# Rotary halves exchanged on VectorE by a shuffle within 32 partitions, in place of swap products on TensorE

## What was changed

The rotary dimensions are laid out anew on the host (columns of the weights, the cached keys, the tables of sine and cosine, and the rotary keys that are handed out), so that a pair lies 16 partitions apart within one block of 32 partitions. VectorE's `stream_shuffle` then exchanges them within each such block. The nine products with `swap` go, and with them the four copies on GpSimd that made `swap`; `query_turned` and `keys_turned` begin with a shuffle, and TensorE does the queries of all pairs one behind the other.

```diff
-        swap = work[:, 6, 0:P]
+        TURN16 = [(i + 16) % 32 for i in range(32)]
...
-            for z in range(4):
-                pool.tensor_copy(swap[:, 32 * z:32 * z + 32], ident[:, 32 * (z ^ 1):32 * (z ^ 1) + 32]).then_inc(swap_done, 1)
...
             def keys_turned():
 
-                dve.wait_ge(krswap_done, 1)
+                dve.wait_ge(krsin_done, 1)
+                dve.wait_ge(acc_done, ACC0[NQ["lat"]] + KL)
+                dve.stream_shuffle(ps[:, 5, 0:T], Ra, TURN16).then_inc(krturn_done, 1)
+                dve.wait_ge(krturn_done, 1)
                 dve.wait_ge(psum_read, QA_N)
                 dve.tensor_tensor(ps[:, 5, 0:T], ps[:, 5, 0:T], tt[:, 0, :], ALU.add).then_inc(krsum_done, 1)
...
             def query_turned(p):
 
+                dve.wait_ge(rope_sin, p + 1)
+                if p == 0:
+                    dve.wait_ge(psum_read, QA_N)
+                elif p == 1:
+                    dve.wait_ge(krlo_done, 1)
+                    kr_ready(dve)
+                else:
+                    dve.wait_ge(qrlo_done, 2 * p - 2)
+                dve.stream_shuffle(turned_bank(p), tt[:, 1 + p % 2, :], TURN16).then_inc(rope_turned, 1)
                 dve.wait_ge(rope_cos, p + 1)
-                dve.wait_ge(rope_swap, p + 1)
+                dve.wait_ge(rope_turned, p + 1)
                 dve.tensor_tensor(turned_bank(p), turned_bank(p), sq[:, p % 2, :], ALU.add).then_inc(qr_done, 1)
...
-            def query_swap(p):
-
-                pe.wait_ge(rope_sin, p + 1)
-                if p == 0:
-                    pe.wait_ge(psum_read, QA_N)
-                elif p == 1:
-                    pe.wait_ge(krlo_done, 1)
-                    kr_ready(pe)
-                else:
-                    pe.wait_ge(qrlo_done, 2 * p - 2)
-                pe.matmul(turned_bank(p), swap, tt[:, 1 + p % 2, :], start=True, stop=True).then_inc(rope_swap, 1)
...
             queries(0)
             pe.wait_ge(cqs_done, KQ)
             norm_sum("lat")
-            pe.wait_ge(krsin_done, 1)
-            pe.wait_ge(swap_done, 4)
-            pe.matmul(ps[:, 5, 0:T], swap, Ra, start=True, stop=True).then_inc(krswap_done, 1)
-            queries(1)
-            for p in range(2, PAIRS, 2):
-                query_swap(p - 2)
-                query_swap(p - 1)
+            for p in range(1, PAIRS):
                 queries(p)
-                queries(p + 1)
-            query_swap(PAIRS - 2)
-            query_swap(PAIRS - 1)
...
+    rope_order = np.arange(ROPE).reshape(2, 2, 16).transpose(1, 0, 2).reshape(ROPE)
...
+    w_uq = np.concatenate([w_uq[..., :NOPE], w_uq[..., NOPE:][..., rope_order]], axis=-1)
...
-        "cosT": np.concatenate([cos] * 4),
-        "sinT": np.concatenate([sin, -sin] * 2),
+        "cosT": np.concatenate([np.concatenate([cos, cos])[rope_order]] * 2),
+        "sinT": np.concatenate([np.concatenate([sin, -sin])[rope_order]] * 2),
```

More of the change, by code:

```diff
@@ L274, in build @@
         silu_done, act_done, ahi_done, alo_done = map(sem, ("silu_done", "act_done", "ahi_done", "alo_done"))
-        swap_done, cqr_done, lat_done, cqs_done, cqhi_done, cqlo_done, krs_done, krsin_done, krswap_done, krsum_done, kr_done, krhi_done, krlo_done = map(
-            sem, ("swap_done", "cqr_done", "lat_done", "cqs_done", "cqhi_done", "cqlo_done", "krs_done", "krsin_done", "krswap_done", "krsum_done", "kr_done", "krhi_done",
+        cqr_done, lat_done, cqs_done, cqhi_done, cqlo_done, krs_done, krsin_done, krturn_done, krsum_done, kr_done, krhi_done, krlo_done = map(
+            sem, ("cqr_done", "lat_done", "cqs_done", "cqhi_done", "cqlo_done", "krs_done", "krsin_done", "krturn_done", "krsum_done", "kr_done", "krhi_done",
                   "krlo_done"))
@@ L280, in build @@
             sem, ("gqs_done", "c_done", "ct_done", "cthi_done", "ctlo_done", "zero_done"))
-        q_done, qnhi_done, qlow_done, rope_cos, rope_sin, rope_swap, qr_done, qrhi_done, qrlo_done = map(
-            sem, ("q_done", "qnhi_done", "qlow_done", "rope_cos", "rope_sin", "rope_swap", "qr_done", "qrhi_done", "qrlo_done"))
+        q_done, qnhi_done, qlow_done, rope_cos, rope_sin, rope_turned, qr_done, qrhi_done, qrlo_done = map(
+            sem, ("q_done", "qnhi_done", "qlow_done", "rope_cos", "rope_sin", "rope_turned", "qr_done", "qrhi_done", "qrlo_done"))
         qns_done, qrs_done, qsr_done, ql_done, qla_done, qlb_done, qlt_done, qsla_done, qslb_done = map(
@@ L1218, in query_rope @@
                 if p > 1:
-                    dve.wait_ge(rope_swap, p - 1)
+                    dve.wait_ge(rope_turned, p - 1)
                     dve.wait_ge(qr_done, p - 1)
@@ L2022 @@
     parts.append(_slabs(x["w_dq"][0], 1))
-    parts.append(_slabs(np.concatenate([x["w_dkv"], x["w_dkv"][:, LAT:]], axis=1), 1))
+    rope_order = np.arange(ROPE).reshape(2, 2, 16).transpose(1, 0, 2).reshape(ROPE)
+    w_kr = x["w_dkv"][:, LAT:][:, rope_order]
+    parts.append(_slabs(np.concatenate([x["w_dkv"][:, :LAT], w_kr, w_kr], axis=1), 1))
     w_uq = x["w_uq"][0].reshape(KQ, P, H, NOPE + ROPE)
+    w_uq = np.concatenate([w_uq[..., :NOPE], w_uq[..., NOPE:][..., rope_order]], axis=-1)
     blocks = []
@@ L2065 @@
             [x["cache_kv_latent"].reshape(PHYS, P, KL, P).transpose(0, 3, 2, 1).reshape(PHYS, P, LAT),
-             x["cache_k_rope"].reshape(PHYS, 2, P // 2, ROPE).transpose(0, 1, 3, 2).reshape(PHYS, P, ROPE),
+             x["cache_k_rope"][..., rope_order].reshape(PHYS, 2, P // 2, ROPE).transpose(0, 1, 3, 2).reshape(PHYS, P, ROPE),
              x["cache_kv_latent"]], axis=-1),
@@ L2083 @@
     ys, c, v = tokens(r["ys_out"]), tokens(r["c_out"]), tokens(r["v_out"])
-    krot = np.ascontiguousarray(r["kr_out"].T)
+    krot = np.ascontiguousarray(r["kr_out"][np.argsort(rope_order)].T)
     return (y[None], ys[:, None], c[:NP_][None], krot[:NP_][None], c[NP_:][:, None], krot[NP_:][:, None],
```

## What the kernel has to compute

```python
def rope(x, pos):
    ...
    x1, x2 = jnp.split(x.astype(jnp.float32), 2, axis=-1)
    return jnp.concatenate([x1 * cos - x2 * sin, x2 * cos + x1 * sin], axis=-1).astype(x.dtype)

def mla_query(hn, w_dq, q_norm, w_uq, w_uk, pos):
    cq = rmsnorm(hn @ w_dq, q_norm)
    q = (cq @ w_uq).reshape(B, L, N_HEADS, QK_NOPE_DIM + QK_ROPE_DIM)
    q_nope, q_rope = q[..., :QK_NOPE_DIM], q[..., QK_NOPE_DIM:]
    q_rope = rope(q_rope, pos)
    ...
```

## Baseline

| | before |
|---|---|
| time, median of 3 runs | 732.77 us (732.61 to 734.72) |
| time of the profiled execution | 733.22 us |
| its span | 731.5 us |
| TensorE busy | 724.8 us (99%) |
| VectorE busy | 310.3 us (42%) |
| ScalarE busy | 409.7 us (56%) |
| GpSimd busy | 536.5 us (73%) |
| TensorE's share of the chain that ended last | 98% |
| granted TensorE clock, mean | 0.999 |

### Its profile

How to read it: one execution, slowest core, us unless ns; L and a number is a source line. 1 busy time by engine, 2 the same in 40 slices (tenths; PEclk the granted TensorE clock), 3 DMA queues, 4 the chain that set the end, 5 groups by cost and what they waited for, 6 DMA issues and landing times.

```text
span 731.5 us, 16665 instructions
## 1 busy us (share of the span) xinstructions
PE 724.8 (99%) x6251; PEld 708.3 (97%) x6251; DVE 310.3 (42%) x775; ACT 409.7 (56%) x751; POOL 536.5 (73%) x256
## 2 busy tenths in 40 slices
PE   9999999999999999999999999999999999999997
PEld 8999999999999999999999888799999999999997
DVE  7536986233333222232588776753233332321101
ACT  7977555465444444555677566665564444444543
POOL 6895778869878888888868122149878888888892
PEclk9999999999999999999999999999999999999999
DMA  7764445657777755666575899326546555555641
GB/s 268 266 199 151 133 159 179 197 173 226 242 230 233 245 174 177 199 202 203 173 258 193 274 328 367 128 71 215 177 151 198 181 190 176 191 178 188 199 161 60
DMA packets 44874, 144.68 MB, mean 198 GB/s; under 512 B 5666, under 2 KB 6050, under 8 KB 44562
## 3 DMA queue, kind: packets, MB, share of 16 engines
q1 hardware_dynamic: 44498, 143.47, 59.4%
q0 software_dynamic: 176, 0.44, 0.2%
q10 hardware_dynamic: 144, 0.02, 0.0%
HBM read 142.42 MB, written 1.48 MB: 197 GB/s over the span
## 4 chain that ended last, share of the span: by engine, by line
PE 98%; ACT 1%; DVE 0%; issue 0%; POOL 0%; ACTq 0%; POOLq 0%
PE ps L1425 29%; PE ps L1426 28%; PE ps L1427 28%; PE ps L1827 1%; PE ps L1803 1%; PE ps L1747 1%; PE ps L1510 1%; PE ps L1517 1%; PE ps L1509 1%; PE ps L1556 1%; PE ps L1489 1%; PE ps L1492 1%; PE ps L1495 1%; PE ps L1478 1%; PE ps L1674 0%; PE ps L1471 0%
## 5 line engine op out<-in xcount | busy, mean ns | idle before, releaser
L438 POOL TENSOR_TENSOR wlo<-raw,whi 128x1024 fp32r<-128x1024 f32 x219 | 522.3, 2408 | 173.7 <-ACT whi L517 173.6
L1425 PE MATMUL ps<-xhi,whi 128*128 128x264 f32 x984 | 281.5, 286 | 0.0
L1426 PE MATMUL ps<-xlo,whi 128*128 128x264 f32 x984 | 278.8, 283 | 0.0
L1427 PE MATMUL ps<-xhi,wlo 128*128 128x264 f32 x984 | 278.6, 283 | 0.0
L517 ACT ACTIVATE whi<-raw 128x1024 fp32r<-128x1024 f32 x219 | 230.5, 1054 | 49.7 <-PE ps L1427 48.3
L1426 PEld LDWEIGHTS ps<-xlo,whi 128*128 128x128 f32 x984 | 185.5, 188 | 0.1
L1425 PEld LDWEIGHTS ps<-xhi,whi 128*128 128x128 f32 x984 | 185.3, 188 | 0.3
L1427 PEld LDWEIGHTS ps<-xhi,wlo 128*128 128x128 f32 x984 | 184.6, 188 | 0.0
L1425 PE MATMUL ps<-ahi,whi 128*128 128x264 f32 x352 | 100.0, 284 | 0.0
L1427 PE MATMUL ps<-ahi,wlo 128*128 128x264 f32 x352 | 99.9, 284 | 0.0
L1426 PE MATMUL ps<-alo,whi 128*128 128x264 f32 x352 | 99.9, 284 | 0.0
(11 more groups left out here) (287 smaller groups left out, 1173.9 us busy)
## 6 DMA issues: line engine op xcount, KB each, us to landing
raw<-w_stream SPq DMA_DIRECT2D x219, 512.0 KB, 3.4
pg<-pages SPq DMA_DIRECT2D x64, 288.0 KB, 4.3
raw<-w_stream SPq DMA_DIRECT2D x8, 256.0 KB, 6.0
pg<-w_ukT SPq DMA_DIRECT2D x1, 2048.0 KB, 9.2
pg<-w_uv SPq DMA_DIRECT2D x1, 2048.0 KB, 10.2
h<-xT SPq DMA_DIRECT2D x4, 264.0 KB, 5.8
wsraw<-wsT SPq DMA_DIRECT2D x1, 512.0 KB, 4.1
bsb<-bs SPq DMA_DIRECT2D x1, 512.0 KB, 4.5
```

The lines of the kernel that those rows point to most:

```text
L438: pool.tensor_tensor(wlo[:, c % RING, :], raw[:, c % RING, :], whi[:, c % RING, :].bitcast(F32), ALU.subtract).then_inc(lo_ready, 1)
L1425: pe.matmul(out, whi_, mhi, start=start, stop=False)
L1426: pe.matmul(out, whi_, mlo, start=False, stop=False)
L1427: return pe.matmul(out, wlo_, mhi, start=False, stop=stop)
```

## On the chip

Change in run time: +0.15%.

The changed kernel takes 733.95 us (median of 20 runs, 733.47 to 735.16), beside 732.73 us for the kernel before (20 runs). The ratio is 1.0015, 95% interval 1.0009 to 1.0022: slower by 1.1 us, with an interval of 0.7 to 1.6 us. Nine products left the engine that was busy 99% of the time, and the kernel became a little slower.

A forecast was written before the change was run, and what follows sets the result against it. TensorE was taken to bound the kernel, with VectorE becoming the limit in the query stage. Groups -0.6, key -0.45 and later scores +0.8 sum to -0.25 us, giving 732.5 us, range 730.0 to 735.2.

The forecast's parts named there:

- two swap products were worth 0.89 us and all nine about 4.0 us: Query and key turns on TensorE: removing the products saves 0.89 us per two, about 4.0 us in all, if nothing replaces them.
- VectorE would become the limit: Query stage, per group: VectorE's work rises from 6.26 to 7.2 us while TensorE's falls from 7.75 to 6.86.
- The size of a shuffle: Each swap product becomes a 128x264 shuffle on VectorE, sized like that stage's 128x264 operations at 0.43 us.
- the strongest way to the other side: Query stage: a shuffle costs 0.43 us more, eight add 3.4 us, kernel about 736 us; chance of slower overall 0.18.
- the gain on TensorE's side: Query groups and key: 0.2 us per group, 0.6 us over three groups, plus 0.45 us for the key's single product.
- the 7.2 us worked out: VectorE's work in a group of two head pairs: 6.26 us busy plus 0.95 us for shuffles and waiting additions.
- The 0.45 us of the key: Key turn: removing the single swap product of the keys from TensorE saves 0.45 us.
- The 7.75 us taken for a group: Query stage: length of a group of two head pairs, with TensorE never idle and VectorE busy 6.26 us.
- the gain "at best": Query stage: a group gains at most 0.55 us once VectorE is the limit; 0.2 expected because VectorE waits for ScalarE's copies.
- The term at the stage's end: End of query stage: nothing hides the last two shuffles, so scores start later by 0.95 us less slack, taken as 0.8.

## Review

### Why the prediction was wrong

The main cause: the exchange went from TensorE, where the nine swap products cost 4.0 us in all, into a chain of dependent steps on VectorE that was already nearly as long as TensorE's work, and TensorE's late starts behind that chain now add up to about 5.0 us. With the shuffles left out of the changed kernel and all else kept, it took 731.30 us, 0.27% under the kernel before; with the shuffles once, 733.95 us, 0.15% over it; with every query shuffle done twice, 737.98 us, 0.69% over it (each by its ratio to runs of the kernel before on the same chip). So the shuffles cost 3.1 us, and even an exchange that costs nothing would have gained only 2.0 of the 4.0 us.

- That two swap products were worth 0.89 us and all nine about 4.0 us, and that VectorE would become the limit, was right. TensorE had no wait in this stage before; now its waits for VectorE are 2.2 us in the list of waits, and the rest of the 5.0 us are short late starts that this list leaves out (0.30 us in place of 0.12 between two starts at banks 1 and 2) and slower restarts behind them. The granted clock was 1.00 in the groups before and after, so it plays no part.
- The size of a shuffle was right: 0.43 us as assumed. The Trainium skill, page "VectorE: DVE Perf Modes", section "The perf-mode tier table", gives a shuffle of 2,048 elements about 2,400 ns (in its bf16 column) and a 32-bit tensor operation 2,293 ns, nearly the same. The trace agrees: 432 ns for the shuffle, 442 ns for the addition behind it. So the strongest way to the other side, a shuffle of twice the cost, did not come about.
- The step that failed is the gain on TensorE's side: 0.2 us for each of the three groups of two head pairs, and 0.45 us for the key, 1.05 us together. Measured on TensorE from the last row sum ahead of the changed work (a product with ones) to the first product of the keys, nothing was gained; 0.15 us was lost, a miss of 1.2 us. The groups took 7.58 and 7.59 us, where they had taken 7.56 and 7.37. VectorE's busy time in them came to 7.07 and 6.59 us, not above the 7.2 us worked out, but busy time is not the length of the chain: between the operations stand waits for VectorE's own results (an addition starts 0.53 us behind its shuffle, where independent operations follow at 0.34 to 0.36) and for ScalarE (0.43 us in one group). The sum took VectorE's busy time, lengthened by the shuffles, and then guessed how much waiting was left, in place of following the chain from one rotary product to the next.
- The 0.45 us of the key had no such term at all: its shuffle was put at nothing, though it stands in the chain that ends in the next rotary products. TensorE waits 0.77 us for these; with the shuffles left out it waited 0.28 us, so the key's shuffle takes back 0.49 us.
- One reading was off without harm. The 7.75 us taken for a group reach past the start of the next two swap products; from one such start to the next it is 7.38 us (390.80 to 398.18 in the chain of waits). VectorE is busy 5.89 us in that stretch, so the gain "at best" stays about 0.55 us.
- That VectorE's time is what TensorE waits for was shown by two more shuffles per group, which made it 0.94 us longer. That the chain, and not the busy time alone, sets the group was shown by two changes of order with the same work. With the rotary products ahead of the shuffles the kernel took 736.76 us, since ScalarE's copies then started later. With both shuffles ahead of both additions, which took 0.42 us out of VectorE's part, the group became only 0.09 us shorter, since ScalarE's copy then came last (0.35 us of waiting), and the kernel took 733.77 us: 0.5 us under the changed kernel by the ratios, with overlapping intervals.
- The term at the stage's end, 0.8 us of later scores, was right: from the first product of the keys to the first score it took 0.73 us longer, with a wait of 0.74 us for the key halves. With the last two pairs alone turned by swap products on TensorE that wait was gone, and the kernel took 733.61 us.

What stays open is a rest of some 0.2 to 0.3 us between the 0.88 us seen up to the first score and the 1.1 us measured; 0.88 us is within the interval of 0.7 to 1.6 us.

### What to carry to other kernels

In this kernel, work moved from the full engine to an idler one would have been free only if the idler engine's chain, with the waits for its own results and for the engines it exchanges with, had stayed shorter than the full engine's remaining work in that stage. Measure that chain from one bank release to the next in the timeline; an average of 42% busy, or even the busy time of the stage, does not show it. Here a product of 0.45 us on the full engine was cheaper than a shuffle of 0.43 us in the middle of a chain of hand-overs. And count late starts as well as listed waits: more than half of the 5.0 us that TensorE lost stood in no list.

### What the runs showed of the hardware

An addition on VectorE with both operands in SBUF was held up by GpSimd: two of them took 4.45 us while GpSimd subtracted weights (2.4 us each subtraction, both operands in SBUF), and 0.77 us while it subtracted nothing. The Trainium skill, page "SBUF — State Buffer", section "Who interferes with whom", says that a VectorE instruction with two SBUF inputs contends with a GpSimd instruction that reads SBUF, and that the pair of ports they share is an exclusive lock; the trace agrees, with 4.45 us beside 0.77. With one operand in PSUM and no shuffles, two additions took 0.77 us from 383.34 us on and were not held up, though GpSimd was subtracting weights then, by its timeline in that run:

```profile
380.25 7.14 POOL L438 TENSOR_TENSOR wlo<-raw,whi 128x1024 fp32r<-128x1024 f32 x3 [2.50 <-ACT whi L514]
```

The kernel without shuffles took 738.94 us with both operands of its additions in SBUF (ratio to the kernel before 1.0082) and 731.30 us with one of them in PSUM (ratio 0.9973).

The loading of the shuffle's selection took 14 to 16 ns ahead of each query shuffle.
